# A decoder block on one core: squares of q and k split into two fp32r parts, summed by two products at the end of a sub-step

## The chip, the cores and the metric

The kernel runs on one core of one Trainium2 chip. The metric is the device time of one execution in microseconds, and lower is better. Times of the kernel before are the median of three runs. The profile is of one further execution, with the hardware profiler on.

## The reference, cut to what matters

A hybrid decoder block over 1024 tokens of width 1024: a state-space branch and an attention branch, merged by gates, then a gated feed-forward part with a causal convolution. The change lies in the attention branch, in the norm of q and k of every head (24 heads of 64 in three patterns of eight):

```python
q = rmsnorm(qkv[:, :, 0], q_norm_g[i]) * scale
k = rmsnorm(qkv[:, :, 1], k_norm_g[i])
v = qkv[:, :, 2]
for g, (window, dilation) in enumerate(ATTN_PATTERNS):   # (128, 1), (512, 4), (2048, 16)
    o_g, lse_g = dilated_window_attention(q[:, :, g], k[:, :, g], v[:, :, g], slopes[g], window, dilation)
...
def rmsnorm(t, g):
    return t * lax.rsqrt(jnp.mean(t * t, axis=-1, keepdims=True) + EPS) * g
```

All of it is f32.

## The kernel before, in words

Every engine has its own instruction stream, written out by hand, with semaphores between them. Large products run on TensorE as three fp32r products each (mm3, L909 to L911): weights and activations are split into a high part, rounded to fp32r, and the remainder (hi and lo). VectorE makes whi (hi, L1673) from a loaded block of weights, POOL makes wlo by a subtraction (lo, L624).

The attention stage (stage_a) walks over four head pairs and, in each, over three patterns. A slot has twelve sub-steps (j = 0 to 11) and does two things at once: it projects q, k and v of the next pair and pattern (index n, three weight blocks, a quarter of a block of 512 columns a sub-step), and it does the attention of the one before (index a). So a slot's TensorE stream mixes the fp32r products of the projection with plain f32 work of the attention: transposes of v (L1005), scores (L1043), transposes of the softmax weights (L1070), the PV products (L1057), and the sums of squares for the norm (L923). Slots follow one another as second, third, first pattern of the projection; a u block, which is a projection only, stands between the second and the third slot of a head pair. The three slots that begin a head pair after the first also finish the merge of the patterns of the pair before (merge_psum and merge_z on VectorE; weigh, L770, on POOL). The work before the slots for the first q, k and v is in first().

For the norm, a half (512 tokens) of q or k is evicted from PSUM by VectorE (evict, L1796, semaphore pev), in the odd sub-steps 1, 3, 5 and 7. ScalarE squares it (square, L1394) into sq, one of two buffers, in the same sub-step of its own stream, ahead of its copy of transposed weights (L1443, semaphore tev). TensorE sums the squares within each head by one plain f32 product with a block of ones (sum_squares, L923) into b_nb, in sub-steps 2, 4, 6 and 8, between the projection's products and the scores. ScalarE then takes the logarithm and the exponent (rnorm, L1402 to L1409), and POOL scales q or k (qk_scale, L737). With gi = 0, 1 for the halves of q and 2, 3 for those of k, a slot has four sums; b_nb is used by the transposes of v in sub-steps 0 and 1 and by others from 9 on.

In ScalarE's stream an even sub-step holds the copy to ptr (L1443), rnorm, and the exponents of the softmax (L1451), an odd one the square and the copy. VectorE's even sub-step holds, where j is a multiple of four, hi of the next weight block, and then the score maxima (L1830, L1834). In sub-step 8 it copies statistics (L1855). lo on POOL waits for hi. In the first sub-steps of a slot that begins a head pair VectorE has merge_psum, the evict, the copy of v, hi and merge_z (L1778, L1780).

After the attention stage the state-space part, the gates, the output projection and the feed-forward part follow, and the change touches none of their arithmetic; one wait is added at the copy of kt (L1487).

Of the kernel before, what the change touches and what calls it, by code (L numbers as in the profile page):

```python
# [29 lines left out]
F32 = mybir.dt.float32  # L30
F32R = mybir.dt.float32r
ALU = mybir.AluOpType
ACT = mybir.ActivationFunctionType

P = 128
# [3 lines left out]
HT = 512  # L39
DH = 64  # L40
HEADS = 8
HP = HEADS // 2
DIL = (1, 4, 16)
# [55 lines left out]
def bass_hybrid_block(nc, xT, wblocks, wup, masks, consts, gmix, gffn, gqk, lam, bmat, cmat, dsk, cw, smallc, out):  # L99
    ctx = ExitStack()  # L100
    with ctx:
        def sem(name):
            return ctx.enter_context(nc.semaphore(name))
# [14 lines left out]
        sb = tensors(ctx)  # L118
        cst_s = sb("cst_s", [P, 3, P])
        ident, blk_ones, ones = cst_s[:, 0], cst_s[:, 1], cst_s[:, 2]  # L120
# [7 lines left out]
        with ExitStack() as s:  # L128
            sb = tensors(s)
# [4 lines left out]
        sb = tensors(ctx)  # L134
        gbuf = sb("gbuf", [P, 2, T + 2])
        cv = sb("cv", [P, T])
        with ExitStack() as s:
            sb = tensors(s)
# [3 lines left out]
        sb = tensors(ctx)  # L142
# [3 lines left out]
        with ExitStack() as s:  # L146
            sb = tensors(s)
# [7 lines left out]
        sb = tensors(ctx)  # L155
# [3 lines left out]
        sb = tensors(h_stack)  # L159
# [4 lines left out]
        with ExitStack() as s:  # L164
            sb = tensors(s)
# [14 lines left out]
        with ExitStack() as s:  # L180
            sb = tensors(s)
            x0 = sb("x0", [P, KC, T])
        with ExitStack() as s:
            sb = tensors(s)
            sb("over_a", [P, 9 * T + T + 2 * T + 4 * T + 4 * HT + HT])
            mask = [sb(f"mask{g}", [P, 2, 256]) for g in range(NPAT)]
            sq = sb("sq", [P, 2, HT])
            rn = sb("rn", [P, 2, HT])
            mx = sb("mx", [P, 2, 2])
            negm = sb("negm", [P, 8, 2])  # L190
            den = sb("den", [P, 8, 2])
            utmp = sb("utmp", [P, CH, NCH])
            rtmp = sb("rtmp", [P, 2, GB, NCH // 2])
            hx = sb("hx", [P, T])
            with ExitStack() as s_prep:
                sb = tensors(s_prep)
                lam_s = sb("lam_s", [P, 3, NGROUP])
                pr = sb("pr", [P, 12, NGROUP])
                er = sb("er", [P, 9, NGROUP])
                ei = sb("ei", [P, 9, NGROUP])  # L200
                mg = sb("mg", [P, 9, NGROUP])
            with ExitStack() as s_ab:
                ab_h1 = tensors(s_ab)("ab_h1", [P, 2, HT])
            ab = (ab_h0, ab_h1)
# [95 lines left out]
        prep_a, prep_b = sem("prep_a"), sem("prep_b")  # L300
        rot_done, rt_out = sem("rot_done"), sem("rt_out")
        rq_done, rden_done = sem("rq_done"), sem("rden_done")
        pev, sq_done, ss_done, rn_done, nrm_done = (sem(x) for x in ("pev", "sq_done", "ss_done", "rn_done", "nrm_done"))
        vt_done, vev_done = sem("vt_done"), sem("vev_done")
        s_done, smx_done, exp_done, t_done, tev, pv_done = (sem(x) for x in ("s_done", "smx_done", "exp_done", "t_done", "tev", "pv_done"))
# [62 lines left out]
        def by_residue(ap, g, h):  # L368

            dil = DIL[g]  # L370
            n = T // dil
            return ap.rearrange("p (r i) -> p i r", r=dil)[:, h * n // 2:(h + 1) * n // 2, :]
# [530 lines left out]
        def _(pe):  # L903
# [15 lines left out]

            def sum_squares(n, gi):  # L920

                pe.wait_ge(sq_done, 4 * n + gi + 1)
                nc.tensor.matmul(b_nb[:], blk_ones, sq[:, gi % 2, :], start=True, stop=True).then_inc(ss_done, 1)  # L923

            def first():

# [52 lines left out]
            def slot(n, g, b, a, ag, hp):  # L979
                par0 = {0: 0, 1: 1, 2: 0}.get(g)  # L980
                for j in range(12):
# [14 lines left out]
                    if a is not None:  # L996
                        if j in (0, 1):
# [6 lines left out]
                            for c in range(4):  # L1004
                                last = nc.tensor.transpose(b_nb[:, c * P:(c + 1) * P], vt[:, (4 * j + c) * P:(4 * j + c + 1) * P], ident)  # L1005
                            last.then_inc(vt_done, 1)
                    if n is not None and j in (2, 4, 6, 8):
                        gi = (j - 2) // 2
                        if gi == 0:
                            pe.wait_ge(vev_done, 2 * a + 2)  # L1010
                        else:
                            pe.wait_ge(ln_done, 4 * n + gi)
                        sum_squares(n, gi)
                    if a is not None and j in (9, 11):
                        h = (j - 9) // 2
                        pe.wait_ge(stat_done, 2 * a + h + 1)
# [16 lines left out]
                    if a is not None:  # L1033
                        if j in (0, 2, 4, 6):
                            if j == 0:
                                pe.wait_ge(nrm_done, 4 * a + 4)
                            else:
                                pe.wait_ge(smx_done, 4 * a + j // 2)
                            for s_ in (j, j + 1):
                                s0 = keys(ag, s_)  # L1040
                                for x in range(2):
                                    r = slice(DH * x, DH * (x + 1))
                                    last = nc.tensor.matmul(b_s[x][:, 256 * (s_ % 2) + s0:256 * (s_ % 2) + 256],  # L1043
                                                            qn[ag][r, s_ * P:(s_ + 1) * P],
                                                            kn[ag][r, (s_ - 1) * P + s0:(s_ + 1) * P], start=True, stop=True)
                            last.then_inc(s_done, 1)
                        if j in (4, 6, 8, 10):
                            for s_ in (j - 4, j - 3):
                                if s_ == 0:
                                    pe.wait_ge(vev_done, 2 * a + 2)  # L1050
                                pe.wait_ge(tev, 8 * a + s_ + 1)
                                k0 = keys(ag, s_) // P
                                for x in range(2):
                                    r = slice(DH * x, DH * (x + 1))
                                    for kb in range(k0, 2):
                                        c = (2 * x + kb) * P
                                        last = nc.tensor.matmul(b_o[s_ // 4][r, (s_ % 4) * P:(s_ % 4 + 1) * P], vv[ag][:, s_ - 1 + kb, r],  # L1057
                                                                ptr[:, s_ % 2, c:c + P], start=kb == k0, stop=kb == 1)
                                last.then_inc(pv_done, 1)
                        if 2 <= j < 10:  # L1060
                            s_ = j - 2
                            pe.wait_ge(exp_done, 8 * a + s_ + 1)
                            if s_ == 0:
                                pe.wait_ge(d_read, 2 * a + 1)
                            else:
                                pe.wait_ge(tev, 8 * a + s_)
                            for x in range(2):
                                for kb in range(keys(ag, s_) // P, 2):
                                    c = (2 * x + kb) * P
                                    last = nc.tensor.transpose(b_t[:, c:c + P], sp[:, s_ % 4, x, kb * P:(kb + 1) * P], ident)  # L1070
                            last.then_inc(t_done, 1)

            def vgroups(ag, hp):

# [279 lines left out]
        def _(act):  # L1354
# [34 lines left out]
            def square(n, g, b, gi):  # L1389

                act.wait_ge(pev, 2 * (b + gi // 2) + gi % 2 + 1)
                if gi >= 2:
                    act.wait_ge(ss_done, 4 * n + gi - 1)
                act.activation(sq[:, gi % 2, :].rearrange("p (i r) -> p i r", r=DIL[g]),  # L1394
                               by_residue((qn if gi < 2 else kn)[g][:, :], g, gi % 2), ACT.Square).then_inc(sq_done, 1)

            def rnorm(n, gi, free):

# [73 lines left out]
            def e1(it, first=False, last=False):  # L1472
# [11 lines left out]
                if not first:  # L1484
                    sigmoid_b(it, 0, 0)
                act.wait_ge(kt_done, it + 1)
                act.activation(kt[:, 0:4], bank[6][0:GC, :].rearrange("p (g s) -> p g s", s=P), ACT.Copy)  # L1487
                act.activation(kt[:, 4:8], bank[7][0:GC, :].rearrange("p (g s) -> p g s", s=P), ACT.Copy).then_inc(kt_ev, 1)
                if first:
# [172 lines left out]
        def _(dve):  # L1662
# [128 lines left out]
            def evict(g, b, gi, ps):  # L1791

                dve.wait_ge(groups, 2 * (b + gi // 2) + gi % 2 + 1)
                dst = (qn[g], kn[g], vt)[gi // 2]
                src, rs = (x.rearrange("p (i r) -> p i r", r=DIL[g]) for x in (ps[:], half(rs0[:], gi % 2)))
                TT(by_residue(dst[:, :], g, gi % 2), src, rs, ALU.mult).then_inc(pev, 1)  # L1796

            def first():

                dve.wait_ge(rs_done, 2)  # L1800
                evict(0, 0, 0, b_proj[0])
                evict(0, 0, 1, b_proj[1])
                hi(3, 1, need=4)
                evict(0, 0, 2, b_s[0])
                evict(0, 0, 3, b_s[1])
                evict(0, 0, 4, b_o[0])
                evict(0, 0, 5, b_o[1])
                dve.wait_ge(const_in, 16 * 2)

            def slot(n, g, b, a, ag, hp):  # L1810
                par0 = {0: 0, 1: 1, 2: 0}.get(g)
                for j in range(12):
# [2 lines left out]
                        hi(b + k + 1, (par0 + k + 1) % 2, need=2 * (b + k))  # L1815
                    if n is not None and a is not None and j == 1:
                        evict(g, b, 0, b_proj[0])
                    if a is not None and j < 2:
                        dve.wait_ge(vt_done, 2 * a + j + 1)
                        V.tensor_copy(vv[ag][:, 4 * j:4 * j + 4, :].rearrange("p c d -> p (c d)"), b_nb[:]).then_inc(vev_done, 1)  # L1820
# [468 lines left out]
```

## Time and profile before

| what | value |
|---|---|
| median of three runs | 1843.38 us (1842.33 to 1845.44) |
| the profiled execution | 1847.69 us |
| its span, first to last instruction | 1845.8 us |
| TensorE busy | 1795.4 us, 97% |
| mean granted TensorE clock | 0.990 of 2.4 GHz |

The profiled execution is 4.3 us above the median of the runs, and 1.9 us of it lie around the span. PE is TensorE's matmul, PEld its weight load, DVE VectorE, ACT ScalarE, POOL GpSimd. Busy time counts neither waits nor branches nor the issue of DMAs. Since matmuls are pipelined, a matmul's duration is longer than the time after which the next begins, so what one costs is read from the starts or from the chain of waits. In a timeline a bracket gives the idle time of the engine before the instruction and what ended it. A plain f32 product shows as two records, an fp32r product as one.

### The profile page before, as it was taken

What the parts mean: (1) busy time and instruction counts of PE and PEld (TensorE: products, weight loads), DVE (VectorE), ACT (ScalarE), POOL (GpSimd) and SP (SyncE); (2) the same over time, 40 slices, a digit from 0 to 9 for tenths busy, and PEclk for the clock granted to TensorE, in tenths of its full rate; (3) what the DMA queues carried; (4) which work ended last, traced back from release to release, by engine and by line L of the source; (5) the groups of instructions that cost most, each with busy time, mean ns of one, the idle gap of its engine ahead of it and who ended that gap; (6) DMA issues with size and microseconds to landing.
All of it is one profiled execution on the core that took longest, in us unless ns stands there. A gap on an engine that the chain in (4) does not pass through costs nothing.

```text
span 1845.8 us, 23996 instructions
## 1 busy us (share of the span) xinstructions
PE 1795.4 (97%) x8628; PEld 1427.0 (77%) x8628; DVE 1019.9 (55%) x1545; ACT 569.2 (31%) x1075; POOL 828.6 (45%) x597
## 2 busy tenths in 40 slices
PE   8999999999999988999899999999999999999997
PEld 6777777777777766788788878788888888888786
DVE  6346645564664587344411232788787787634644
ACT  6533444353344423111411221543333333000000
POOL 7536444653643375554344444265555455222221
PEclk9999999999999998999999999999999999999999
DMA  4111111211111113445411134323223222345211
GB/s 172 35 40 55 47 49 40 76 40 40 47 52 47 40 52 98 110 114 147 139 68 68 68 137 159 137 80 102 69 71 99 68 94 99 126 152 195 85 53 50
DMA packets 64186, 158.00 MB, mean 86 GB/s; under 512 B 10912, under 2 KB 27680, under 8 KB 64112
## 3 DMA queue, kind: packets, MB, share of 16 engines
q1 hardware_dynamic: 51856, 145.35, 23.8%
q10 hardware_dynamic: 11792, 10.04, 2.0%
q0 software_dynamic: 464, 1.62, 0.2%
q8 instruction: 46, 0.75, 0.2%
q14 instruction: 28, 0.23, 0.0%
HBM read 123.54 MB, written 32.26 MB: 84 GB/s over the span
## 4 chain that ended last, share of the span: by engine, by line
PE 73%; issue 12%; DVE 8%; POOL 5%; ACT 1%; DMA 1%; POOLq 0%; SPq 0%; DVEq 0%
PE bank L909 9%; PE bank L911 9%; PE bank L910 9%; PE bank L1278 7%; PE bank L1280 7%; PE bank L1279 7%; PE bank L1336 4%; PE bank L1338 4%; PE bank L1337 4%; PE bank L923 2%; PE bank L1057 2%; PE bank L1070 2%; PE bank L1043 2%; POOL wlo L624 1%; POOL t L858 1%
## 5 line engine op out<-in xcount | busy, mean ns | idle before, releaser
L909 PE MATMUL bank<-hhi,whi 128*128 128x512 f32 x1024 | 421.0, 411 | 5.1 <-DVE hlo L1717 4.6
L911 PE MATMUL bank<-hhi,wlo 128*128 128x512 f32 x1024 | 405.1, 396 | 0.0
L910 PE MATMUL bank<-hlo,whi 128*128 128x512 f32 x1024 | 404.9, 395 | 0.0
L624 POOL TENSOR_TENSOR wlo<-raw,whi 128x1024 fp32r<-128x1024 f32 (+1 forms) x84 | 196.5, 2340 | 281.4 <-DVE whi L1673 279.4
L909 PEld LDWEIGHTS bank<-hhi,whi 128*128 128x128 f32 x1024 | 193.9, 189 | 52.1 <-issue 9.0
L911 PEld LDWEIGHTS bank<-hhi,wlo 128*128 128x128 f32 x1024 | 193.5, 189 | 45.2
L910 PEld LDWEIGHTS bank<-hlo,whi 128*128 128x128 f32 x1024 | 194.2, 190 | 39.6 <-issue 1.2
L1830 DVE CUSTOM_DVE_ANT_0 sp<-bank,mask 128x128 f32<-128x128 f32 (+1 forms) x192 | 56.3, 348 | 113.6 <-PE bank L1043 111.7
L1451 ACT ACTIVATE sp<-sp,negm 128x128 f32<-128x128 f32 (+1 forms) x192 | 83.9, 439 | 107.4 <-DVE negm L1834 107.3
L1673 DVE CAST whi<-raw 128x1024 fp32r<-128x1024 f32 (+1 forms) x84 | 62.3, 741 | 95.1 <-PE bank L911 64.8
L882 POOL TENSOR_TENSOR plo<-st,phi 128x512 fp32r<-128x512 f32 x60 | 79.6, 1329 | 58.7 <-ACT phi L1585 57.4
L2131 DVE CAST fhi<-ff 128x1024 fp32r (+1 forms) x44 | 31.4, 715 | 125.5 <-PE bank L1338 125.5
L1443 ACT ACTIVATE ptr<-bank 128x256 f32<-128x256 f32 (+1 forms) x96 | 45.5, 474 | 165.1 <-PE bank L1070 165.1
L1278 PE MATMUL bank<-thi,phi 128*128 128x512 f32 x240 | 94.8, 395 | 0.0
L1279 PE MATMUL bank<-tlo,phi 128*128 128x512 f32 x240 | 94.7, 395 | 0.0
L1280 PE MATMUL bank<-thi,plo 128*128 128x512 f32 x240 | 94.6, 394 | 0.0
L737 POOL TENSOR_TENSOR kn<-kn,rn 128x512 f32<-128x512 f32 x24 | 35.8, 1493 | 97.9 <-ACT rn L1405 97.9
L882 POOL TENSOR_TENSOR qlo<-pair,qhi 128x512 fp32r<-128x512 f32 x40 | 68.5, 1733 | 13.9 <-ACT qhi L1585 13.9
L1336 PE MATMUL bank<-fhi,whi 128*128 128x512 f32 x176 | 70.2, 399 | 2.3 <-DVE osb L2191 1.4
L895 POOL TENSOR_TENSOR dlo<-raw,dhi 128x1024 fp32r<-128x1024 f32 x11 | 26.8, 2437 | 100.3 <-DVE dhi L2124 100.3
L1338 PE MATMUL bank<-fhi,wlo 128*128 128x512 f32 x176 | 69.5, 395 | 0.0
L1337 PE MATMUL bank<-flo,whi 128*128 128x512 f32 x176 | 69.4, 395 | 0.0
(304 smaller groups left out, 3946.6 us busy)
## 6 DMA issues: line engine op xcount, KB each, us to landing
raw<-in_wblocks SPq DMA_DIRECT2D x98, 512.0 KB, 3.6
pair<-in_wblocks SPq DMA_DIRECT2D x40, 512.0 KB, 4.7
ff_scr<-ffo SPq DMA_DIRECT2D x22, 512.0 KB, 5.9
ff<-ff_scr SPq DMA_DIRECT2D x22, 512.0 KB, 4.0
rt<-rt_scr SPq DMA_DIRECT2D x8, 516.0 KB, 6.8
x<-in_xT SPq DMA_DIRECT2D x8, 512.0 KB, 8.7
zb_scr<-zb SPq DMA_DIRECT2D x8, 512.0 KB, 3.2
zb<-zb_scr SPq DMA_DIRECT2D x8, 512.0 KB, 3.3
```

The source lines that it names most:

```text
L624: pool.tensor_tensor(wlo[par][:, 0:cols], raw[par][:, 0:cols], whi[par][:, 0:cols].bitcast(F32), ALU.subtract).then_inc(lo_done, 1)
L882: pool.tensor_tensor(piece[i][1], weights(u_par)[i], piece[i][0].bitcast(F32), ALU.subtract).then_inc(lo_p, 1)
L909: nc.tensor.matmul(ps, a, x, start=start and k == k_list[0], stop=False)
L910: nc.tensor.matmul(ps, a, y, start=False, stop=False)
L911: last = nc.tensor.matmul(ps, b, x, start=False, stop=stop and k == k_list[-1])
L1278: nc.tensor.matmul(pbank(i), a[:, r], xh, start=c == 0, stop=False)
L1279: nc.tensor.matmul(pbank(i), a[:, r], xl, start=False, stop=False)
L1280: last = nc.tensor.matmul(pbank(i), b[:, r], xh, start=False, stop=c == KC // 2 - 1)
L1336: nc.tensor.matmul(ps, dhi[par][:, r], x, start=start and c == 0, stop=False)
L1337: nc.tensor.matmul(ps, dhi[par][:, r], y, start=False, stop=False)
L1338: last = nc.tensor.matmul(ps, dlo[par][:, r], x, start=False, stop=stop and c == 1)
L1451: last = act.activation(sp[:, s_ % 4, x, s0:], sp[:, s_ % 4, x, s0:], ACT.Exp, bias=negm[:, s_, x:x + 1], accum_out=den[:, s_, x:x + 1])
```

## The change

The square is written twice by ScalarE: once rounded to fp32r (sqh), once as f32 (sq). VectorE subtracts them into a second fp32r part (sql, square_lo). TensorE sums by two fp32r products into the same bank, with an fp32r copy of the block of ones. The products stand at the end of sub-steps 2, 4, 6 and 8 now, after the transposes; square_lo stands near the head of the same sub-steps in VectorE's stream, behind hi. sqh and sql have one buffer each, so a square waits for the sum before it. TensorE waits for square_lo where it waited for the square. The new tiles move others in SBUF, and the copy of kt gets a wait for the last merge.

```diff
--- before.py
+++ after.py
@@ -184,6 +184,9 @@
             sb = tensors(s)
             sb("over_a", [P, 9 * T + T + 2 * T + 4 * T + 4 * HT + HT])
             mask = [sb(f"mask{g}", [P, 2, 256]) for g in range(NPAT)]
+            sql = sb("sql", [P, HT], F32R)
+            sqh = sb("sqh", [P, HT], F32R)
+            ones_r = sb("ones_r", [P, P], F32R)
             sq = sb("sq", [P, 2, HT])
             rn = sb("rn", [P, 2, HT])
             mx = sb("mx", [P, 2, 2])
@@ -300,6 +303,7 @@
         prep_a, prep_b = sem("prep_a"), sem("prep_b")
         rot_done, rt_out = sem("rot_done"), sem("rt_out")
         rq_done, rden_done = sem("rq_done"), sem("rden_done")
+        sql_done, ones_done = sem("sql_done"), sem("ones_done")
         pev, sq_done, ss_done, rn_done, nrm_done = (sem(x) for x in ("pev", "sq_done", "ss_done", "rn_done", "nrm_done"))
         vt_done, vev_done = sem("vt_done"), sem("vev_done")
         s_done, smx_done, exp_done, t_done, tev, pv_done = (sem(x) for x in ("s_done", "smx_done", "exp_done", "t_done", "tev", "pv_done"))
@@ -919,8 +923,9 @@
 
             def sum_squares(n, gi):
 
-                pe.wait_ge(sq_done, 4 * n + gi + 1)
-                nc.tensor.matmul(b_nb[:], blk_ones, sq[:, gi % 2, :], start=True, stop=True).then_inc(ss_done, 1)
+                pe.wait_ge(sql_done, 4 * n + gi + 1)
+                nc.tensor.matmul(b_nb[:], ones_r[:], sqh[:], start=True, stop=False)
+                nc.tensor.matmul(b_nb[:], ones_r[:], sql[:], start=False, stop=True).then_inc(ss_done, 1)
 
             def first():
 
@@ -1004,13 +1009,6 @@
                             for c in range(4):
                                 last = nc.tensor.transpose(b_nb[:, c * P:(c + 1) * P], vt[:, (4 * j + c) * P:(4 * j + c + 1) * P], ident)
                             last.then_inc(vt_done, 1)
-                    if n is not None and j in (2, 4, 6, 8):
-                        gi = (j - 2) // 2
-                        if gi == 0:
-                            pe.wait_ge(vev_done, 2 * a + 2)
-                        else:
-                            pe.wait_ge(ln_done, 4 * n + gi)
-                        sum_squares(n, gi)
                     if a is not None and j in (9, 11):
                         h = (j - 9) // 2
                         pe.wait_ge(stat_done, 2 * a + h + 1)
@@ -1069,6 +1067,13 @@
                                     c = (2 * x + kb) * P
                                     last = nc.tensor.transpose(b_t[:, c:c + P], sp[:, s_ % 4, x, kb * P:(kb + 1) * P], ident)
                             last.then_inc(t_done, 1)
+                    if n is not None and j in (2, 4, 6, 8):
+                        gi = (j - 2) // 2
+                        if gi == 0:
+                            pe.wait_ge(vev_done, 2 * a + 2)
+                        else:
+                            pe.wait_ge(ln_done, 4 * n + gi)
+                        sum_squares(n, gi)
 
             def vgroups(ag, hp):
 
@@ -1389,10 +1394,11 @@
             def square(n, g, b, gi):
 
                 act.wait_ge(pev, 2 * (b + gi // 2) + gi % 2 + 1)
-                if gi >= 2:
-                    act.wait_ge(ss_done, 4 * n + gi - 1)
-                act.activation(sq[:, gi % 2, :].rearrange("p (i r) -> p i r", r=DIL[g]),
-                               by_residue((qn if gi < 2 else kn)[g][:, :], g, gi % 2), ACT.Square).then_inc(sq_done, 1)
+                if gi:
+                    act.wait_ge(ss_done, 4 * n + gi)
+                x = by_residue((qn if gi < 2 else kn)[g][:, :], g, gi % 2)
+                act.activation(sqh[:].rearrange("p (i r) -> p i r", r=DIL[g]), x, ACT.Square)
+                act.activation(sq[:, gi % 2, :].rearrange("p (i r) -> p i r", r=DIL[g]), x, ACT.Square).then_inc(sq_done, 1)
 
             def rnorm(n, gi, free):
 
@@ -1484,6 +1490,8 @@
                 if not first:
                     sigmoid_b(it, 0, 0)
                 act.wait_ge(kt_done, it + 1)
+                if first:
+                    act.wait_ge(merged, 4 * HP + 2)
                 act.activation(kt[:, 0:4], bank[6][0:GC, :].rearrange("p (g s) -> p g s", s=P), ACT.Copy)
                 act.activation(kt[:, 4:8], bank[7][0:GC, :].rearrange("p (g s) -> p g s", s=P), ACT.Copy).then_inc(kt_ev, 1)
                 if first:
@@ -1795,16 +1803,29 @@
                 src, rs = (x.rearrange("p (i r) -> p i r", r=DIL[g]) for x in (ps[:], half(rs0[:], gi % 2)))
                 TT(by_residue(dst[:, :], g, gi % 2), src, rs, ALU.mult).then_inc(pev, 1)
 
+            def square_lo(n, gi):
+
+                dve.wait_ge(sq_done, 4 * n + gi + 1)
+                if n or gi:
+                    dve.wait_ge(ss_done, 4 * n + gi)
+                TT(sql[:], sq[:, gi % 2, :], sqh[:].bitcast(F32), ALU.subtract).then_inc(sql_done, 1)
+
             def first():
 
+                dve.wait_ge(cst_in, 16)
+                V.tensor_copy(ones_r[:], blk_ones).then_inc(ones_done, 1)
                 dve.wait_ge(rs_done, 2)
                 evict(0, 0, 0, b_proj[0])
                 evict(0, 0, 1, b_proj[1])
                 hi(3, 1, need=4)
                 evict(0, 0, 2, b_s[0])
                 evict(0, 0, 3, b_s[1])
+                square_lo(0, 0)
                 evict(0, 0, 4, b_o[0])
+                square_lo(0, 1)
+                square_lo(0, 2)
                 evict(0, 0, 5, b_o[1])
+                square_lo(0, 3)
                 dve.wait_ge(const_in, 16 * 2)
 
             def slot(n, g, b, a, ag, hp):
@@ -1815,6 +1836,8 @@
                         hi(b + k + 1, (par0 + k + 1) % 2, need=2 * (b + k))
                     if n is not None and a is not None and j == 1:
                         evict(g, b, 0, b_proj[0])
+                    if n is not None and j in (2, 4, 6, 8):
+                        square_lo(n, j // 2 - 1)
                     if a is not None and j < 2:
                         dve.wait_ge(vt_done, 2 * a + j + 1)
                         V.tensor_copy(vv[ag][:, 4 * j:4 * j + 4, :].rearrange("p c d -> p (c d)"), b_nb[:]).then_inc(vev_done, 1)
```

## Rows read from the trace of the kernel before

**Rows 1.** The page's first part: busy time, share of the span, instructions.
```profile
PE 1795.4 (97%) x8628; PEld 1427.0 (77%) x8628; DVE 1019.9 (55%) x1545; ACT 569.2 (31%) x1075; POOL 828.6 (45%) x597
```

**Rows 2.** Windows: length, busy time of each engine, granted clock, DMA share, GB/s.
```profile
60.00:645.00 585.00, 579.80 (x3202) 441.51 (x3201) 314.23 (x694) 256.12 (x619) 274.31 (x246) 1.00 0.15 47
```

**Rows 3.** Groups by line and form, TensorE; idle before the group at the end.
```profile
L923 PE MATMUL bank<-sq,cst_s 128*128 128x512 f32 x96 | 49.5, 597 | 5.2 <-ACT sq L1394 5.2
```

**Rows 4.** Chain of waits, 303 to 315 us: start, us, what.
```profile
305.81 0.86 PE bank L923 x2
...
312.73 0.23 PE bank L911
```

**Rows 5.** Subtractions by line, VectorE: shortest, median and longest in ns.
```profile
L2042 DVE TENSOR_TENSOR st<-pair,st x20: 691/692/694, 1201.9 to 1560.0; 128x512 f32<-128x512 f32 x20
L2038 DVE TENSOR_TENSOR st<-pair x20: 682/1786/1789, 1200.5 to 1556.5; 128x512 f32<-128x512 f32 x20
```

**Rows 6.** Timeline, 303 to 313 us: start, us, engine, line [idle before].
```profile
304.33 2.48 POOL L624 TENSOR_TENSOR wlo<-raw,whi 128x1024 fp32r<-128x1024 f32 x1 [1.16 <-DVE whi L1673]
304.49 2.61 DVE L1855 COPY hx<-den 128x512 f32<-128x512 f32 x1
...
307.65 0.48 PE L909 MATMUL bank<-hhi,whi 128*128 128x512 f32 x1
...
311.98 0.42 DVE L1855 COPY rtmp<-den 128x512 f32<-128x512 f32 x1
```

**Rows 7.** Timeline, 276 to 283 us.
```profile
277.72 1.16 ACT L1394 ACTIVATE sq<-qn 128x512 f32<-128x512 f32 x1 [0.61 <-DVE qn L1796]
...
278.94 2.36 POOL L624 TENSOR_TENSOR wlo<-raw,whi 128x1024 fp32r<-128x1024 f32 x1 [9.99 <-DVE whi L1673]
...
281.65 0.48 PE L909 MATMUL bank<-hhi,whi 128*128 128x512 f32 x1
...
281.93 0.38 ACT L1443 ACTIVATE ptr<-bank 128x256 f32<-128x256 f32 x1 [3.05 <-PE bank L1070]
```

**Rows 8.** Timeline, 224 to 240 us, the start of a head pair.
```profile
225.84 3.05 POOL L624 TENSOR_TENSOR wlo<-raw,whi 128x1024 fp32r<-128x1024 f32 x1 [0.77 <-DVE whi L1673]
...
225.99 1.10 PE L923 MATMUL bank<-sq,cst_s 128*128 128x512 f32 x2 [0.30 <-ACT sq L1394]
226.74 3.09 DVE L1780 TENSOR_TENSOR run_z<-run_z,t_z 128x512 f32<-128x512 f32 x1
...
228.28 0.48 PE L909 MATMUL bank<-hhi,whi 128*128 128x512 f32 x1
...
228.85 2.33 POOL L770 TENSOR_TENSOR num<-num,t_num 128x512 f32<-128x512 f32 x1
...
234.17 0.40 PE L911 MATMUL bank<-hhi,wlo 128*128 128x512 f32 x1
...
235.95 1.10 PE L923 MATMUL bank<-sq,cst_s 128*128 128x512 f32 x2 [1.38 <-ACT sq L1394]
...
239.31 0.47 PE L909 MATMUL bank<-hhi,whi 128*128 128x512 f32 x1
```

**Rows 9.** Timeline, 45 to 59 us, in first() and behind it.
```profile
46.38 1.02 PE L923 MATMUL bank<-sq,cst_s 128*128 128x512 f32 x2
46.58 0.69 DVE L1796 TENSOR_TENSOR vt<-bank,rs 128x512 f32<-128x512 f32 x1 [4.46 <-PE bank L911]
46.60 0.73 POOL L633 TENSOR_TENSOR rtmp<-ei,pr 128x256 f32<-128x256 f32 x1
...
58.36 0.93 PE L1043 MATMUL bank<-kn,qn 64*128 64x128 f32 x8 [0.46 <-POOL kn L737]
```

**Rows 10.** Windows, four us long.
```profile
772.00:776.00 4.00, 4.00 (x21) 4.00 (x20) 0.00 (x0) 0.32 (x1) 0.00 (x0) 0.50 0.51 197
```

**Rows 11.** Timeline of TensorE, 768 to 780 us.
```profile
770.15 0.79 PE L1122 MATMUL bank<-uu,mm_ 128*128 128x128 f32 x2 [2.99 <-DVE wt L1909]
...
775.43 0.64 PE L1122 MATMUL bank<-uu,mm_ 128*128 128x128 f32 x2
```

## The prediction

> **What bounds the kernel now.** I read the page's first part first: TensorE is busy for 97% of the span, the others for 31 to 55% [rows 1]. A busy TensorE row alone says little, so next the stretch in which the changed code runs, 60 to 645 us: TensorE is busy 579.8 of 585 us at full clock [rows 2]. Then the costliest groups by line: the idle time in front of TensorE's L923, the sums of squares, is 5.2 us, all of it spent on the squares of ScalarE [rows 3], and that is all that TensorE waits for in the stretch (585 - 579.8). So it goes at TensorE's pace, and an instruction less on TensorE is time less, as long as nothing that feeds it gets late. What feeds it is then the question.
>
> **What the products give back.** The sums run 48 times, 96 records [rows 3]: a plain f32 product is two records. On the chain of waits a pair costs 0.86 us, an fp32r product over the same 512 columns 0.23 [rows 4]. Two fp32r products: 0.47. Gain 0.86 - 0.47 = **0.39 us** a sum, 48 x 0.39 = 18.7 us at most. Switching between f32 and fp32r adds nothing: each even sub-step goes from fp32r to f32 and back once, and with the products at its end it still does. The Trainium skill, page "TensorE: Matmul & The Clock Gate", section "Back-to-back issue gap", gives an isolated warm 512-column product about 216 ns; by that estimate the gain would be 0.43 a sum, 20.6 in all. The rows' 0.23 is for this kernel and is used.
>
> **What it adds.** ScalarE writes each square twice. One costs 1.16 us in a strided slot [rows 7]. VectorE gets 48 subtractions (square_lo). Nearest rows: the same size and operand kinds takes 0.69 us where nothing is beside it, 1.79 in the median where POOL works [rows 5]. I take 0.69 free. Beside POOL the upper bound is the rest of POOL's instruction and then some 0.55: at L1855 a copy that takes 0.42 alone took 2.61, because wlo ran until 306.81, and it ended 0.3 after that [rows 6]; for a subtraction I add the difference of 0.69 and 0.42. This matters, because TensorE now waits for square_lo and no longer for ScalarE, and square_lo stands at the head of VectorE's even sub-steps, right behind hi, whose end starts wlo (2.4 us) on POOL. Behind a late square_lo on VectorE stand the softmax maxima (L1830); ScalarE takes their result only after rnorm, so that costs nothing. rnorm's own start moves by less than the copy L1443 that ScalarE does ahead of it: covered too. If these covers were gone, each would cost the few tenths of rival (c).
>
> Before the copy L1443 at 281.93 ScalarE waits 3.05 us for TensorE [rows 7]; the second square takes 1.16 of that, so I charge it nothing. The copy to ones_r lies where VectorE waits for rs, and the new wait on merged behind a merge that POOL does earlier: nothing. No DMA and no queue of SP is touched; the moved products pass only TensorE's own small f32 products.
>
> **The sum, by the place in the slot.** Eleven slots carry sums at j = 2, 4, 6, 8, and first() has four. TensorE would come to the new products 0.86 before the old start of the next block (L909), since L923 is gone from in front; the operand is there 0.55 + 0.1 after POOL lets go.
> - j=6 (11): no wlo near. 11 x 0.39 = +4.3 us.
> - j=4 outside the slots named below (8): wlo stands in the way, but scores and PV products now lie in front of the sum and cover it. 8 x 0.39 = +3.1.
> - j=8 (11): no scores there. Operand 306.81 + 0.65 = 307.5, wanted at 307.65 - 0.86 = 306.8 [rows 6]. Stall 0.65, net -0.26, in four slots; about -0.2 in the three with the shorter blocks of scores, +0.1 in the four with the longer ones. Together -1.2.
> - j=2: in four slots wlo ends at 278.94 + 2.36 = 281.30, operand at 281.95, wanted at 281.65 - 0.86 = 280.8 [rows 7]. Stall 1.15, net -0.76, four times; the very first slot -0.5; three slots behind a u block, where POOL is in short rotations, +0.39. Together -2.3.
> - j=2 to 4 of the three slots that begin a head pair (the rows are of the first). VectorE's run_z (L1780) is held by wlo and ends at 229.83; square_lo stands behind it, against POOL's L770, which ends at 231.18: operand at 231.8. TensorE, without L923 and its 0.30 of waiting, is through at 228.28 - 0.30 - 0.86 = 227.1 and waits **4.7 us**. From there: 0.47 for the products, 234.17 + 0.23 - 228.28 = 6.1 for the next two blocks, 239.31 - 235.95 - 0.86 = 2.5 for the small products, 0.47 for the second sum: 241.3, where the old kernel was at 239.31 [rows 8]. The old wait of 1.38 is gone in this. Net -2.0, three times, -6.0.
> - first(): square_lo of the second and fourth sum stands behind an evict of v, which needs the half-block just finished. Before, L923 ran at 46.38, the evict at 46.58 and POOL's L633 until 47.33 [rows 9]; now the sum waits for all of these and square_lo, 47.33 + 0.65 = 48.0. Stalls of 1.6, twice, against four gains of 0.39, and ScalarE squares only one at a time: the first scores, at 58.36, wait for the last scaling on POOL. -1.8.
>
> 4.3 + 3.1 - 1.2 - 2.3 - 6.0 - 1.8 = -3.9: a loss of 3.9 us.
>
> **The clock.** After TensorE's wait of 2.99 us at 770.15 its records take 0.64 us up to 775.43 and beyond [rows 11], and 772 to 776 shows a granted clock of 0.50, 1.2 of 2.4 GHz [rows 10]. So some 5.7 us at half speed, 2.9 lost. The wait of 1.38 us at 235.95 let nothing fall, the whole stretch has 1.00 [rows 2, 8]. Waits of 4.7 us are longer than either. Bounds for each head pair: 0 (the clock holds) and 2.9. I take 2.0, nearer to the row with a fall: 3 x 2.0 = 6.0. Total loss **9.9 us**.
>
> The profiled execution took 1847.7 us, span 1845.8; with 9.9 more it would take 1857.6. The median of the runs stands 4.3 lower, at 1843.4, so I forecast 1843.4 + 9.9 = **1853**.
>
> **Rivals.** (a) The same stalls, but the clock holds: 1843.4 + 3.9 = 1847. For it: 1.00 in all of 60 to 645. Against: 0.50 after 2.99 us.
>
> (b) It goes **faster**: POOL does not hold square_lo up, which starts when ScalarE is done. Then 38 sums outside first() and the starts of head pairs gain 0.39 (14.8), those starts lose only 1.0 each (run_z's own end plus 0.69), first() 1.1: 1843.4 - 10.7 = 1833. It turns on whether a subtraction with two SBUF inputs runs beside wlo. Against it: 3.09 us for L1780 [rows 8]. The Trainium skill, page "SBUF — State Buffer", section "Who interferes with whom", speaks against it too: a VectorE instruction with two SBUF inputs contends with a GpSimd instruction that reads SBUF, and the one that comes second fully blocks. The trace agrees, 2.61 us for 0.42. If even those starts and first() were covered, the gain would be 18.7 us: 1825.
>
> (c) ScalarE becomes the bound: its second square makes the copies to ptr late, and each of the 33 steady sums loses 0.3 more: another 10 us, 1863. For it: 1.16 us a square. Against: 3.05 us of idle time [rows 7].
>
> That the new products are not cheaper is unlikely: fp32r takes 0.23 in all its records.
>
> **Chances.** Forecast 0.38, (a) 0.20, (b) 0.26 and its full cover 0.04, (c) 0.12. The range 1833 to 1861 leaves out the full cover, most of (c) and the lower edge of (b). About 0.2%, 3.7 us, is what a measurement can tell from no change. Slower: 0.35 of the forecast, (c) 0.12, 0.08 of (a): 0.55. Same: 0.11 of (a), 0.03 of the forecast, 0.02 of (b): 0.16. Faster: the rest, 0.29.
>
> **What would show it.** Right: TensorE idle for almost 5 us before the new products near 227 to 232 us and at the two later starts of head pairs, then a granted clock under 1.00; square_lo of 1.5 us and more beside wlo; 0.47 us for the pair of products on the chain. Wrong: square_lo at 0.69 throughout, TensorE's waits no longer than before, pairs of sub-steps shorter by 0.39; or TensorE waiting for ptr (L1443), which is (c).

## The result, and the profile after

The changed kernel takes 1858.44 us, the median of 7 runs (1855.13 to 1866.16), beside 1844.88 for the kernel before, also of 7: a ratio of 1.0083 over all the runs (1.0074 by the medians alone), with an interval of 1.0065 to 1.0101. It is slower, by 13.6 us by the medians. The profiled execution took 1858.4 us with a span of 1856.3; before, 1847.7 and 1845.8. Spans can be set against each other place by place, and that is done below; they differ by less than the medians, because the profiled execution of the kernel before was longer than all of its 7 runs (1842.33 to 1845.78).

TensorE's busy time fell and its waits grew. The page's first part, after (busy, share, instructions), answers to [rows 1]:

```profile
PE 1784.8 (96%) x8628; PEld 1426.5 (77%) x8628; DVE 1045.7 (56%) x1594; ACT 614.6 (33%) x1123; POOL 831.4 (45%) x597
```

TensorE is busy for 10.6 us less, and the span is 10.5 us longer. What it waited for from 0 to 700 us (total, times, longest) says where:

```profile
PE bank L927 <- DVE sql L1811: 23.1, 13, 4.7
```

The subtraction's durations (shortest, median, longest in ns; first and last start):

```profile
L1811 DVE TENSOR_TENSOR sql<-sq,sqh x48: 680/1289/2392, 42.0 to 642.5; 128x512 fp32r<-128x512 f32 x48
```

The 5.2 us in front of the sums [rows 3] became 23.1. Half of the subtractions take 1.29 us or more, where the shortest takes 0.68. The timeline at the first start of a head pair answers to [rows 8]:

```profile
226.88 3.04 POOL L628 TENSOR_TENSOR wlo<-raw,whi 128x1024 fp32r<-128x1024 f32 x1 [0.81 <-DVE whi L1681]
227.68 0.21 PEld L1068 LDWEIGHTS bank<-cst_s,sp 128*128 128x128 f32 x2 [0.33 <-issue]
227.68 0.44 PE L1068 MATMUL bank<-cst_s,sp 128*128 128x128 f32 x2
227.80 3.02 DVE L1788 TENSOR_TENSOR run_z<-run_z,t_z 128x512 f32<-128x512 f32 x1
...
229.88 2.22 POOL L774 TENSOR_TENSOR num<-num,t_num 128x512 f32<-128x512 f32 x1
...
231.04 1.62 DVE L1811 TENSOR_TENSOR sql<-sq,sqh 128x512 fp32r<-128x512 f32 x1 [0.23 <-DVE run_z L1788]
...
232.80 0.77 PE L927 MATMUL bank<-sqh,ones_r 128*128 128x512 f32 x1 [4.68 <-DVE sql L1811]
```

Read it from the bottom: TensorE idles 4.68 us for sql; sql takes 1.62, because POOL's L774 began before it; and it stands behind run_z, which wlo held for 3.02. Windows of four us there (length, TensorE busy, granted clock, DMA share, GB/s):

```profile
226.00:230.00 4.00, 2.12 (x13) 1.00 0.00 0
230.00:234.00 4.00, 1.20 (x3) 0.77 0.37 131
234.00:238.00 4.00, 4.00 (x10) 0.50 0.00 0
238.00:242.00 4.00, 4.00 (x19) 0.88 0.00 0
```

The granted clock drops to its half, 1.2 GHz, as the wait ends, and stands there through the next window. Behind the second wait a window shows 0.65, behind the third one shows 0.50. Where the operand is there in time the pair of products costs what was forecast, 0.24 + 0.23 us on the chain of waits:

```profile
304.57 0.24 PE bank L927
304.81 0.23 PE bank L928
```

A slot's length can be read from one start of L1010 (L1005 before), its transposes of v, to the next. Differences to the kernel before, in us (a minus sign is time gained); the last columns are kernels of the experiments:

| place | forecast | after | move alone | POOL yields | both reorderings | copy first |
|---|---|---|---|---|---|---|
| first() up to the first transposes of v | +1.8 | +2.0 | -0.1 | +2.2 | +0.8 | +0.9 |
| first slot | -0.4 | -0.9 | +0.1 | -1.9 | -0.7 | -0.8 |
| four slots, j = 2 strided | +0.24 | +0.31, +0.22, +0.22, +0.18 | 0.0 to +0.1 | -1.1 to -1.2 | -1.1 to -1.2 | -1.6 |
| three slots behind a u block | -1.0 | -0.4 | +0.1 | -1.0 to -1.1 | -1.0 to -1.1 | -1.0 to -1.1 |
| three starts of head pairs | +3.5 | +4.2, +2.9, +3.8 | -1.1 to -1.2 | -0.1 | -2.6 to -2.8 | -2.9 to -3.0 |

(The slots' names are those of the forecast, whose terms are added here by slot.) The rest of the span, behind the last of these marks, took 1194.9 to 1199.1 us in the profiled executions of these kernels, 1197.5 in the changed one and 1198.7 in the kernel before. These differences of up to 4 us follow no edit and were not explained, so the places in the table are safer than whole spans.

### The profile page after: what moved, and what is told of

Its sections match the earlier page's. It is cut to its first block, busy times and chain, and to the rows that moved or that the text cites. A ratio compares the mean times of both kernels' runs of the same rounds, so it can differ in the third digit from the quotient of the medians.

```text
span 1856.3 us, 24153 instructions
## 1 busy us (share of the span) xinstructions
PE 1784.8 (96%) x8628; PEld 1426.5 (77%) x8628; DVE 1045.7 (56%) x1594; ACT 614.6 (33%) x1123; POOL 831.4 (45%) x597
## 3 DMA queue, kind: packets, MB, share of 16 engines
q0 software_dynamic: 464, 1.62, 0.2%
## 4 chain that ended last, share of the span: by engine, by line
PE 66%; issue 12%; DVE 10%; POOL 8%; ACT 2%; DMA 1%; POOLq 0%; SPq 0%; DVEq 0%
PE bank L913 8%; PE bank L915 7%; PE bank L914 7%; PE bank L1283 7%; PE bank L1285 7%; PE bank L1284 7%; PE bank L1341 4%; PE bank L1343 4%; PE bank L1342 4%; PE bank L1055 2%; POOL wlo L628 2%; PE bank L1068 1%; PE bank L1041 1%; POOL t L862 1%; DVE sql L1811 1%
## 5 line engine op out<-in xcount | busy, mean ns | idle before, releaser
L1811 DVE TENSOR_TENSOR sql<-sq,sqh 128x512 fp32r<-128x512 f32 x48 | 58.7, 1223 | 60.0 <-ACT sq L1401 59.3
```

## The experiments

The theory: VectorE's subtraction is held up by POOL and by its place in VectorE's queue; TensorE waits for it; its clock falls after the long waits. Rivals: ScalarE's doubled squares (1), the queue alone (2), the move itself (3).

**POOL yields.** In POOL's part of a slot:

```
 if n is not None and j % 4 == 0:
     k = j // 4 + 1
+    pool.wait_ge(sql_done, 4 * n + (0, 1, 2, 4)[k])
     lo(b + k, (par0 + k) % 2)
```

> The changed kernel, but POOL's low parts of the weights at j = 0, 4 and 8 wait until the subtraction of j = 2, 4 and 8 is done, so that none of them runs while VectorE makes sql. Theory (POOL holds the subtraction up): the starts of head pairs lose about 1 us each where they lost 3.6, with no fall of the clock, the sums at j = 2 and 8 gain 0.39 us each, first() still loses 2: 1833 to 1839 us, faster than before, and the subtractions take 0.7 us. Rival 1 (ScalarE's doubled squares make the operand late): no change against the changed kernel, 1855 to 1860. Rival 2 (only the place behind the merges in VectorE's queue matters): the plain slots gain some 3 us, the starts of head pairs keep waiting over 3 us: 1852 to 1856.

1837.07 us, ratio 0.9962 (0.9950 to 0.9974): faster than before, as the theory had it. The subtraction's durations:

```profile
L1812 DVE TENSOR_TENSOR sql<-sq,sqh x48: 676/693/1326, 42.2 to 623.2; 128x512 fp32r<-128x512 f32 x48
```

The timeline at the first start of a head pair, and behind it the window there:

```profile
226.14 0.69 DVE L1812 TENSOR_TENSOR sql<-sq,sqh 128x512 fp32r<-128x512 f32 x1 [0.23 <-DVE run_z L1789]
...
226.91 2.39 POOL L628 TENSOR_TENSOR wlo<-raw,whi 128x1024 fp32r<-128x1024 f32 x1 [3.74 <-DVE sql L1812]
...
226.98 0.47 PE L928 MATMUL bank<-sqh,ones_r 128*128 128x512 f32 x1 [1.73 <-DVE sql L1812]
```

```profile
226.00:230.00 4.00, 3.02 (x9) 0.71 0.00 0
```

The median went from 1.29 to 0.69 us with not an instruction of VectorE changed. One thing came otherwise: the starts of head pairs were to lose about 1 us each with the clock held. The clock fell here too, after waits of 1.73, 1.71 and 1.78 us, and still these starts are 0.1 us shorter than in the kernel before.

**No subtraction.** The 48 calls of square_lo go, TensorE waits on sq_done, and the second product reads sqh: the low part is left out, and the high part is summed twice.

> The changed kernel without VectorE's 48 subtractions: both products read the high part, so the low part is left out of the sums; ScalarE still writes each square twice, and TensorE waits for ScalarE. Theory: nearly the whole gain of 48 x 0.39 = 18.7 us comes out, less the chain of first(), 1825 to 1831 us. Rival 1 (ScalarE is what makes it late): 1850 or more, since ScalarE does the same work as in the changed kernel.

1836.09 us, 0.9951 (0.9937 to 0.9964). Rival 1 as the cause falls: ScalarE does all that it did, and 22 us are gone. But the theory missed by 5 us. The timeline shows where:

```profile
222.00 3.11 POOL L628 TENSOR_TENSOR wlo<-raw,whi 128x1024 fp32r<-128x1024 f32 x1 [0.78 <-DVE whi L1681]
...
222.95 3.11 DVE L1788 TENSOR_TENSOR run_z<-run_z,t_z 128x512 f32<-128x512 f32 x1
...
228.97 0.51 ACT L1457 ACTIVATE sp<-sp,negm 128x256 f32<-128x256 f32 x1 [2.91 <-DVE negm L1851]
...
233.57 0.66 PE L1055 MATMUL bank<-ptr,vv 128*64 128x128 f32 x8 [2.23 <-ACT ptr L1449]
```

wlo still holds run_z; the softmax maxima behind it come late, so does ScalarE's exponential and with it the copy to ptr, and TensorE waits 2.23 us there, three times, with a granted clock of 0.57 behind the first. The hold found another way to TensorE.

**One square.** ScalarE's second activation goes; square_lo subtracts sqh from itself, so that the low part is zero.

> The changed kernel with one square of ScalarE in place of two: the plain f32 square is left out and the subtraction takes the high part from itself, so that the low part is zero; VectorE and POOL do what they do in the changed kernel. Theory: the time stays within 3 us of the changed kernel, 1853 to 1858 us, and the waits of over 4 us at the starts of head pairs stay. Rival 1: the loss goes away, 1845 or less.

1854.76 us, 1.0058 (1.0044 to 1.0072): the loss stays, and so do the waits at the starts of head pairs, 4.63 to 4.67 us. The second square may have some part in it: the interval overlaps that of the changed kernel, but in the traces three of the four strided slots are 1.2 us shorter than there. At j = 2 of a strided slot, this kernel first, then the changed one:

```profile
117.77 0.69 DVE L1810 TENSOR_TENSOR sql<-sqh 128x512 fp32r<-128x512 f32 x1
...
117.81 2.89 POOL L628 TENSOR_TENSOR wlo<-raw,whi 128x1024 fp32r<-128x1024 f32 x1 [10.33 <-DVE whi L1680]
```

```profile
117.66 2.36 POOL L628 TENSOR_TENSOR wlo<-raw,whi 128x1024 fp32r<-128x1024 f32 x1 [10.31 <-DVE whi L1681]
...
118.64 1.93 DVE L1811 TENSOR_TENSOR sql<-sq,sqh 128x512 fp32r<-128x512 f32 x1 [1.13 <-ACT sq L1401]
...
120.72 0.47 PE L927 MATMUL bank<-sqh,ones_r 128*128 128x512 f32 x1 [0.97 <-DVE sql L1811]
```

With one square the subtraction comes 0.04 us ahead of wlo, takes 0.69, and wlo is the one that is held (2.89). With two it comes 0.98 us behind and takes 1.93. The second square costs nothing of itself there; it decides who is first.

**The move alone.** The kernel before, with its f32 sum moved to the end of the sub-step.

> The kernel before with its plain f32 sums moved to the end of the sub-step, and nothing else. Theory: the 5.2 us that TensorE waited there for the squares are covered by scores and PV products: 1838 to 1843 us. Rival 3 (the late place itself costs, since the copies and norms behind the sum come later): 1848 or more.

1842.73 us, 0.9991 (0.9982 to 1.0000), within the theory's range. The table has -1.1 us at each of the three starts of head pairs and nothing elsewhere: the move is free, and rival 3 falls.

**The split alone.** The products at their old place, ahead of the scores.

> The changed kernel with the products at their old place, ahead of the scores, and all else as in the changed kernel. Theory: without the scores and PV products in front, the chain of two squares and a subtraction is bare at nearly every sum, 0.5 to 1.5 us each with falls of the clock: 1865 to 1910 us, slower than the changed kernel. If the move covers nothing: within 3 us of the changed kernel.

1919.62 us, 1.0405 (1.0389 to 1.0420), beyond the range expected on the slow side. What TensorE waited for up to 700 us:

```profile
PE bank L927 <- DVE sql L1811: 77.7, 42, 6.1
```

So 42 of 48 sums wait without the cover. The move is what makes the split bearable.

**The queue alone.** At starts of head pairs square_lo(n, 0) stands between the two operations of merge_z (the condition and the call are left out here):

```
 link(TT(nz, nz, split2(ab[h][:, 0, :], ag), ALU.mult))
+if between is not None:
+    square_lo(between, 0)
 dve.wait_ge(d_read, 2 * a + h + 2)
```

> The changed kernel with one thing moved: at the three starts of head pairs VectorE makes the first sql between the two operations on run_z and not behind both; POOL does not yield. Theory (POOL's hold and the queue each have a part): the subtraction comes right behind POOL's start of wlo and is held to its end, 1.4 us or more; TensorE waits 1.5 to 2.2 us there where it waited 4.7: 1846 to 1851 us. Rival 2 (only the place in the queue matters): the subtraction takes 0.7 us, TensorE waits under 0.8: 1843 or less.

1847.80 us, 1.0015 (1.0006 to 1.0025), as the theory had it but for the wait, which is longer than 2.2:

```profile
226.54 3.08 POOL L628 TENSOR_TENSOR wlo<-raw,whi 128x1024 fp32r<-128x1024 f32 x1 [0.83 <-DVE whi L1681]
...
227.66 2.51 DVE L1813 TENSOR_TENSOR sql<-sq,sqh 128x512 fp32r<-128x512 f32 x1 [0.19 <-DVE run_z L1786]
...
230.09 2.42 DVE L1790 TENSOR_TENSOR run_z<-run_z,t_z 128x512 f32<-128x512 f32 x1
...
230.31 0.77 PE L927 MATMUL bank<-sqh,ones_r 128*128 128x512 f32 x1 [2.51 <-DVE sql L1813]
```

Rival 2 falls as the whole cause: at its new place the subtraction is still held for 2.51 us. The place and the hold each have a share: waits of 4.7 us with both, 2.5 without the place, 1.7 without the hold.

**Both, and first() reordered.** POOL yields, the early place, and in first():

```
 square_lo(0, 0)
+square_lo(0, 1)
 evict(0, 0, 4, b_o[0])
-square_lo(0, 1)
 square_lo(0, 2)
+square_lo(0, 3)
 evict(0, 0, 5, b_o[1])
-square_lo(0, 3)
```

> The changed kernel in which POOL yields, with that early place of the subtraction at the starts of head pairs, and in first() the second and fourth subtraction ahead of the eviction of v that stood before each. Theory: TensorE's waits at the starts of head pairs go from 1.7 us to about 0.6 and the clock stays at 1.00 there, worth 1 to 1.5 us each over the kernel in which POOL yields; first() no longer loses 2 us; 1829 to 1833 us. If waits of 1.7 us cost nothing beyond themselves, and the place in the queue of first() is not what cost it 2 us: 1834 or more.

1828.80 us, 0.9912 (0.9898 to 0.9925), just under the range. The first start of a head pair in the timeline, and the windows behind it:

```profile
224.90 0.69 DVE L1814 TENSOR_TENSOR sql<-sq,sqh 128x512 fp32r<-128x512 f32 x1 [0.23 <-DVE run_z L1787]
...
225.74 0.47 PE L928 MATMUL bank<-sqh,ones_r 128*128 128x512 f32 x1 [0.71 <-DVE sql L1814]
```

```profile
226.00:230.00 4.00, 4.00 (x21) 1.00 0.13 9
230.00:234.00 4.00, 4.00 (x29) 1.00 0.30 122
```

The wait is 0.71 us, the clock stays, and each start gains 2.5 to 2.7 us over the kernel in which POOL yields, of which 1.0 to 1.1 is the shorter wait. The rest fits the clock: in the kernel in which POOL yields, four-us windows behind two of these waits show 0.57, so some 3.4 us at half speed and, by that estimate, 1.7 us lost. first() still loses 0.8: there the second subtraction now meets wlo, and takes 2.08 us.

**The same without POOL's waits.** VectorE makes the next high part (hi) behind square_lo at j = 2, 4 and 8, so that wlo can't start earlier.

> The same as the kernel with both reorderings, but without POOL's waits: VectorE makes the high part of the next weights behind the subtraction, so that POOL cannot start the low part before it is done. Theory: the same as there, 1828 to 1834 us, with subtractions of 0.7 us. If it is not the meeting with wlo but something in POOL's own wait that helped: 1840 or more.

1831.99 us, 0.9927 (0.9913 to 0.9941): the order is what helps, whoever enforces it. Up to the last mark of the table it lags by 4.5 us. Of this 1.7 is in first() and the first slot, where wlo came 0.27 us ahead of the first subtraction, which took 2.65. The rest is 1.0 at each start of a head pair: there the late hi makes wlo late, and TensorE waits 0.35 to 0.38 us for it, and 0.18 more for a copy to ptr.

**One square, with all that.** The kernel with both reorderings and one square, as above.

> The kernel with POOL's yielding and both reorderings, with one square of ScalarE in place of two, so that the low part is zero. Theory (once nothing on VectorE holds the subtraction up, the second square costs only where it makes the last copies to ptr late, 0.4 us at j = 8 of the slots with strided squares): 1824 to 1828 us, 1 to 4 us less than with two squares. If ScalarE's second square costs nothing: no change from 1829. If it is a bound at most sums (0.3 us each): 1816 to 1820.

1825.32 us, 0.9894 (0.9878 to 0.9911): 3.5 us less by the medians, within the theory's range. The two intervals overlap; up to the last mark the traces are 3.6 us apart. ScalarE is no bound at most sums.

**The copy first.** On ScalarE, the copy to ptr ahead of the squares at odd j; all else as with both reorderings.

> The kernel with POOL's yielding and both reorderings; on ScalarE the copy to ptr of the odd sub-steps stands ahead of the two squares and not behind them. Theory: the PV products of j = 8 no longer wait for that copy, and most of what one square less brings comes back: 1825 to 1828 us. If the squares are then late by the copy's 0.6 us and the sums wait for them: 1829 or more.

1827.37 us, 0.9900 (0.9884 to 0.9917), the lowest median with all of the computation in it, and faster than the kernel before and the changed one. From the kernel with both reorderings the two intervals don't tell it apart; the trace does, by 0.4 us in each strided slot. TensorE at j = 8 there, without and then with the copy first:

```profile
142.25 0.44 PE L1056 MATMUL bank<-ptr,vv 128*64 128x128 f32 x4
142.93 0.66 PE L1056 MATMUL bank<-ptr,vv 128*64 128x128 f32 x8 [0.23 <-ACT ptr L1450]
143.52 0.44 PE L1069 MATMUL bank<-cst_s,sp 128*128 128x128 f32 x2
```

```profile
142.20 0.93 PE L1056 MATMUL bank<-ptr,vv 128*64 128x128 f32 x12
143.06 0.44 PE L1069 MATMUL bank<-cst_s,sp 128*128 128x128 f32 x2
```

## Why the prediction was right, and where it missed

The forecast was 1853, 0.5% above what was there before; 1858.4 was measured, inside the range and on the forecast side. The working against the profiled execution said 1857.6 and it took 1858.4. That second agreement is partly luck. Up to the last mark of the table the changed kernel lost 11.8 us where 9.9 were forecast; the rest of the span was 1.2 us shorter in this execution than in the one before. And the profiled execution before stood 4.3 us above its median, this one stands at its median. By the medians the loss is 13.6 us, 3.7 more than forecast: 1.9 of it is in these places, where the slots behind the u blocks alone miss by 1.8 (below), and where the other 1.8 lies is open.

- **Gain per sum.** Right where nothing is late: 0.47 us for the pair, 0.39 gained. In the kernel with the copy first a strided slot gains 1.6 us, four times 0.39.
- **The starts of head pairs.** The mechanism and the wait are as forecast: 4.7 us, measured 4.68, 4.69 and 4.67. Experiments show both of its parts, POOL's hold and the queue.
- **The clock.** It fell at all three starts, so rival (a) is out. 2.0 us was taken for each. Against the kernel with both reorderings, whose clock held, these slots lost 6.8, 5.6 and 6.6 us, of which the longer waits are 4.0 each; some 2.9, 1.6 and 2.6 are left, 7.1 in all for 6.0. The granted clock bears this out: behind the three waits it stood at half for 6.2, 3.4 and 5.6 us, and half of that, 3.1, 1.7 and 2.8, is an estimate of what it cost.
- **j = 2.** A stall of 1.15 was forecast for the strided slots, 0.92 to 0.99 is in the trace as idle time; in the first slot 0.7. By the starts of TensorE's blocks the strided slots lost 0.75 to 0.82 there, where the forecast had 0.76.
- **j = 8, ScalarE's second square.** This step missed a second bound. In strided slots a stall of 0.65 for sql was forecast; no idle time for sql shows, but the PV products, which stand ahead of the sum, waited for the copy to ptr, because it stands behind the second square:

```profile
143.54 1.12 ACT L1401 ACTIVATE sq<-kn 128x512 f32<-128x512 f32 x1
...
144.56 0.58 ACT L1449 ACTIVATE ptr<-bank 128x512 f32<-128x512 f32 x1
...
145.19 0.67 PE L1055 MATMUL bank<-ptr,vv 128*64 128x128 f32 x8 [0.25 <-ACT ptr L1449]
```

  "I charge it nothing" rested on 3.05 us of ScalarE's idle time at j = 2 [rows 7]; at j = 8 there is none. By the starts of its blocks TensorE lost 0.19 us at j = 8 of a strided slot, for a forecast of 0.26, so the sum hides the miss. The forecast bound is there, but covered: sql ends at 145.99 and the sum starts at 146.14, 0.15 behind it. In the kernel with one square, where the wait for ptr is gone, TensorE idles 0.34 us for sql, starts the same 0.15 behind it and loses the same 0.19. The two bounds lie side by side, and the second square costs its 0.4 where the first is gone: in the kernels in which POOL yields, one square or the copy first brings it back. It is rival (c)'s mechanism, at one place of the slot and not at all sums.
- **The slots behind a u block.** This step missed too. Forecast to gain 1.0 us, they gained 0.4. The wait at j = 8 is 0.52, near the forecast, and costs 0.38 net by the starts of the blocks, where 0.2 was taken. What fails is the term "+0.39" at j = 2: TensorE comes to the products of j = 4 earlier, and there it meets the next wlo, which stands behind POOL's rotations:

```profile
348.37 2.40 POOL L628 TENSOR_TENSOR wlo<-raw,whi 128x1024 fp32r<-128x1024 f32 x1 [0.18 <-POOL rt L641]
...
350.82 0.50 PE L913 MATMUL bank<-hhi,whi 128*128 128x512 f32 x1 [0.17 <-POOL wlo L628]
```

  The products of j = 4 start within 0.05 us of where they started in the kernel before, counted from the start of the slot, so the gain at j = 2 is gone. In the kernel before, wlo ended 0.37 us ahead of them. In the changed one it ends 0.35 us later in this slot, as a rotation that starts beside the subtraction takes 1.17 us for 0.84. Without the subtractions wlo ends as early as before, and 0.28 to 0.34 us of the gain stay.
- **first().** 1.8 forecast, 2.0 measured, with waits of 1.47 and 1.48 us for the subtractions behind the evictions of v.
- **Rival (b)**, POOL not in the way, is out for the changed kernel. With POOL made to yield, 1837 came out, 4 us above its 1833: first() lost 2.2 where it had 1.1, and the strided slots and those behind a u block gained 1.0 to 1.2 each where it had four times 0.39.

The Trainium skill, page "SBUF — State Buffer", section "Who interferes with whom", says that the order of issue decides who blocks. The rows at 117.7 us agree: 0.04 us ahead, and POOL pays; 0.98 behind, and VectorE does. The 2.61 us for 0.42 that the prediction set beside this page are of a copy, with one input; its row for two inputs in SBUF is the 3.09 us of L1780.

## What to carry to other kernels

An operand that is moved to another engine takes on that engine's queue and its neighbours: look at what runs beside it and at what stands ahead of it, at each place where it is made, before counting the gain. Where a VectorE instruction with two inputs in SBUF and one of POOL's meet, as here, the order of the two is a choice, and the one that TensorE waits for should be first. Idle time in front of an instruction covers an addition only at the sub-step where it was read, and time saved on TensorE counts only up to the next operand that it then waits for.

## What the runs showed of the hardware

- **The hold works both ways.** wlo, 2.36 us when it is first, takes 2.89 when a subtraction of 0.69 starts 0.04 us ahead of it; in the kernel with both reorderings a run_z beside it takes 1.09 and wlo 3.15.
- **The clock fell after shorter waits than the 2.99 us that the prediction read.** It held after single TensorE waits of 0.71, 0.97, 1.48 and 1.61 us, and fell at 1.73, 1.84 (where hi stands behind the subtraction), 2.23, 2.51 and 4.68. The kernel before has such a fall as well, behind the stretch that the change is in: after waits of 1.83 and 0.87 us the window from 664 to 668 us shows 0.65. It isn't certain: in the kernel with the queue alone, of three waits of about 2.5 us two came with a fall (the first row is behind one of them), and one was followed by a window at 1.00 (second row):

```profile
230.00:234.00 4.00, 3.69 (x9) 0.50 0.41 131
...
396.00:400.00 4.00, 4.00 (x21) 1.00 0.21 84
```
